# Layer 0's second gathered up pass: every chunk multiplied as three products of rounded parts

### Which function is being tuned?

```python
def peer_ffn(h, wq, subkeys, u_tab, v_tab):
    def block(hb):                                    # 128 tokens
        q = (hb @ wq).reshape(PEER_BLOCK, PEER_HEADS, 2, PEER_DK // 2)
        s = jnp.einsum('thpd,hpnd->thpn', q, subkeys)
        top_s, top_i = lax.top_k(s, PEER_TOPK)
        ...
        a = jax.nn.gelu(jnp.einsum('td,thkd->thk', hb, u_tab[idx]), approximate=False)
        return jnp.einsum('thk,thkd->td', (g * a).astype(hb.dtype), v_tab[idx])
```

### What does the change do?

`some_plain` answers no everywhere. So `highs_of` is 128 for the pass instead of 64, `per` is 1 instead of 2, and every chunk takes the split way: a rounding copy on ScalarE, a subtraction on VectorE, 24 matmuls. wS is then used as two buffers in turn instead of one, a slot of the ring comes free when the subtraction has read it, and the next tokens' columns are put into hP instead of hQ, which lay over wS's second buffer.

```diff
 def some_plain(layer, f):
 
-    return layer < DEPTH - 1 and f > first_block(layer)
+    return False
 
 
 def highs_of(layer, f):
     return PK // 2 if some_plain(layer, f) else PK
```

### Where does the old version spend its time?

The page is one execution under the profiler, slowest core; times in us unless marked ns, Lnnn a source line. Parts: engine busy times, 40 slices in busy tenths (PEclk is TensorE's granted clock), DMA queues, the critical chain, the costliest instruction groups (busy, mean ns, idle before and its releaser), DMA issues.

```text
span 4920.7 us, 75651 instructions
## 1 busy us (share of the span) xinstructions
PE 4554.3 (93%) x25798; PEld 3850.3 (78%) x25798; DVE 3127.9 (64%) x6247; ACT 1532.9 (31%) x2757; POOL 1839.6 (37%) x1918
## 2 busy tenths in 40 slices
PE   8889889999999987999999877899999978999997
PEld 6659778999989975666666565788899977888886
DVE  2663554767558866666666646555575775777777
ACT  2233441544422234000000133333253454233232
POOL 1110220000157767777776301022000045766742
PEclk9899999999999999999999997899999999999999
DMA  4331122656659982999999822212465734999997
GB/s 162 103 120 52 39 69 107 201 191 211 204 197 398 391 310 92 387 386 389 394 403 400 312 101 77 69 59 67 147 217 166 226 128 141 359 359 356 361 358 260
DMA packets 316700, 1103.74 MB, mean 224 GB/s; under 512 B 59393, under 2 KB 108673, under 8 KB 267873
## 3 DMA queue, kind: packets, MB, share of 16 engines
q1 hardware_dynamic: 165024, 648.09, 37.3%
q0 software_dynamic: 151488, 453.35, 24.5%
HBM read 1037.13 MB, written 62.03 MB: 223 GB/s over the span
## 4 chain that ended last, share of the span: by engine, by line
PE 75%; DVE 7%; POOL 6%; issue 5%; ACT 3%; DMA 2%; POOLq 1%; ACTq 0%; DVEq 0%; PEldq 0%; SPq 0%
PE PS L1352 18%; PE PS L1277 15%; PE PS L1361 9%; PE PS L1376 7%; PE PS L1222 6%; POOL arena L671 4%; PE PS L939 3%; PE PS L937 3%; PE PS L1180 3%; PE PS L1019 2%; DMA arena<-in_experts,arena 2%; PE PS L998 1%; PE PS L1259 1%; POOL arena L677 1%; POOLq L406 1%
## 5 line engine op out<-in xcount | busy, mean ns | idle before, releaser
L671 POOL DMA_INDIRECT arena<-hx,arena x768 | 825.1, 1074 | 603.0 <-POOLq L406 331.1
L1277 PE MATMUL PS<-hS,wS 128*128 128x256 f32 x7680 | 960.2, 286 | 34.2 <-ACT wS L1677 21.0
L1277 PEld LDWEIGHTS PS<-hS,wS 128*128 128x128 f32 x7680 | 940.3, 193 | 44.7 <-issue 18.8
L1352 PE MATMUL PS<-hS,ring 128*128 128x256 f32 x4096 | 927.3, 379 | 10.2 <-POOLq L406 10.2
L1352 PEld LDWEIGHTS PS<-hS,ring 128*128 128x128 f32 x4096 | 778.7, 190 | 173.8 <-issue 60.3
L2471 DVE SCALAR_TENSOR_TENSOR PS<-arena,PS 128x1024 f32<-128x1024 f32 x462 | 593.7, 1285 | 111.8 <-DMA arena<-in_experts,arena 99.4
L677 POOL DMA_INDIRECT arena<-in_experts,arena x465 | 461.2, 992 | 330.0 <-DVE PS L2471 217.9
L2501 DVE TENSOR_TENSOR wS<-ring,wS 128x1024 fp32r<-128x1024 f32 x320 | 391.7, 1224 | 290.4 <-ACT wS L1677 235.8
L2471 DVE SCALAR_TENSOR_TENSOR PS<-spare,arena,PS 128x1024 f32<-128x1024 f32 x300 | 386.1, 1287 | 132.3 <-DMA spare<-in_experts,arena 118.1
L1361 PE MATMUL PS<-ring,arena 128*128 128x512 f32 x1024 | 460.2, 592 | 0.0
L1795 ACT ACTIVATE arena<-PS 128x256 f32<-128x256 f32 x256 | 98.7, 385 | 1133.2 <-PE PS L1352 1133.2
(11 more groups left out here) (331 smaller groups left out, 6441.1 us busy)
## 6 DMA issues: line engine op xcount, KB each, us to landing
ring<-in_experts SPq DMA_DIRECT2D x256, 1024.0 KB
ring<-in_experts SPq DMA_DIRECT2D x384, 512.0 KB
ring<-in_wcat SPq DMA_DIRECT2D x80, 1024.0 KB
hx<-arena SPq DMA_DIRECT2D x384, 128.0 KB, 3.2
ring<-in_wq SPq DMA_DIRECT2D x40, 1024.0 KB
arena<-in_rpb POOLq DMA_DIRECT2D x96, 128.0 KB, 2.6
arena<-hx,arena POOLq DMA_INDIRECT x768, 6.3
arena<-xs POOLq DMA_DIRECT2D x20, 512.0 KB, 7.6
```

What stands on the lines that cost most here:

```text
L671: pool.indirect_dma_start(out=aX[n][:, k:k + 1], out_offset=None, in_=src, in_offset=bass.IndirectOffsetOnAxis(ap=at[:, k:k + 1], axis=0)) ...
L1277: mm = pe.matmul(bank[6 + c % 2][:, 0:PASS], u[:, k, :], hS[:, h, k, :], start=(part == 0 and k == 0), stop=(part == 2 and k == KD - 1))
L1352: mm = pe.matmul(bank[c % 2][:, 0:PASS], u[:, k, :], hS[:, 0, k, :].bitcast(F32), start=(k == 0), stop=(k == KD - 1))
```

### What were the times without the change?

| | |
|---|---|
| time, median of 3 runs | 4923.45 us (4921.53 to 4925.01) |
| the profiled execution | 4922.35 us, span 4920.7 us |
| busy: PE, DVE, POOL, ACT | 4554.3 us, 3127.9 us, 1839.6 us, 1532.9 us |
| layer 0's second pass, first product to last | about 1325 to 1812 us |

### Did it help?

Run time went up by 0.79%.

The kernel became slower: 4962.77 us (median of 9 runs, 4953.07 to 4975.3) against 4923.53 us (10 runs, 4917.22 to 4929.76) in runs beside each other. That is 1.0079 times the time before, 95% interval 1.0069 to 1.0089, or +39.2 us. The profiled execution of the changed kernel took 4967.85 us, its span is 4966.2 us.

The account below looks back on a forecast made before the run. The prediction took GpSimd's row chain to set the pace after chunk 15, hiding most of TensorE's gain. Adding 20 us for held issues, less some 5 us at the tail and from the second buffer, gave +15 us: 4938 us, range 4912 to 4960.

Parts of the forecast that it names:

- TensorE gains 0.57 us per chunk that is split instead of plain, but the row chain hides it: 64 chunks at 0.57 us would save TensorE 36 us; after chunk 15, GpSimd's 351 us row chain mostly hides 32 us.
- I put the new subtractions at 20 us more: After chunk 15, 56 added VectorE subtractions of 1.22 us lengthen GpSimd's chain of indirect DMA issues by 20 us.
- Some 5 us less at the tail and from the second buffer: At the pass's tail and from wS's second buffer, a saving of some 5 us, set against the 20 us.
- VectorE close to its limit at 3.2 us per chunk: After chunk 15, VectorE's own work comes to about 3.2 us per chunk, close to its limit.
- The strongest way to the other side: Row chain not lengthened, TensorE runs ahead in the queries' neighbourhood and the tail: saves about 15 us, 4908 us.

### Why was the prediction right on the direction and wrong on the size?

The forecast was 4938 us, 15 us more than before, in a range of 4912 to 4960 us. Measured were 4962.77 us, 39.2 us more.

**The main cause.** The kernel is 39.2 us slower since the 56 subtractions that the change adds behind the queries read both inputs from SBUF, and an indirect DMA issue of GpSimd that meets such an operation is held until it has ended. GpSimd fetches the value rows and activations of 128 rows beside this pass, a row chain of 256 issues, one right behind the other. They grew from 272.5 to 313.2 us with the same idle time in front of them, and the part of the pass behind the queries by 41.7 us. Shown by a pair of runs: the kernel before with 53 idle subtractions of the same size added took 4962.64 us with both inputs in SBUF and 4929.78 us with one of them in PSUM, beside 4923.92 us without them. Of the issues that met only such an added subtraction, 34 of 37 took more than 1.0 us in the first and none of 27 in the second. The changed kernel with one input of the added subtractions in PSUM took 4932.87 us.

**"TensorE gains 0.57 us per chunk that is split instead of plain, but the row chain hides it": right that it is hidden, but the row chain isn't alone in it.** With the added subtractions cut to 8 columns and TensorE making every chunk in 24 matmuls, the kernel took 4925.64 us, no less than before. But with 64 issues moved out of the chain besides, the pass got only 3 us shorter where the row chain as the only limit would have given 25 us: ScalarE then waited 47.5 us for chunks at 407 GB/s. The kernel before moved 389 GB/s in this stretch, so a second limit, that of the transfers, stood beside the chain, and the prediction doesn't have it. Little of TensorE's 36 us was ever to be had here.

**"I put the new subtractions at 20 us more": the step that failed.** The mechanism was the right one, the size half, and the prediction gives no reason for it. It had priced the subtractions and routing operations already there at some 30 us of held issues, which is right (30.8 us over 0.944 us for each of 256 issues), and took the 56 new subtractions as cheaper, some 0.36 us each. They cost 40.7 us, 0.73 us each; the 53 added to the kernel before cost 36 us in the chain's length, 0.69 us each. Twice as many subtractions cost more than twice as much, 71.5 us against 30.8 us. The lengths of the issues show where the rise lies: 28 more of them took 1.5 to 2.1 us, which is 27.3 us of the 40.7 us, and six took over 3 us, which is 13.3 us; those of 1.0 to 1.5 us cost as much as before. Those six began 0.02 us behind a subtraction with a second operation of two SBUF inputs right behind it, and were held through both. Why so many more issues meet a subtraction near its start, where it costs most, stays open.

**"Some 5 us less at the tail and from the second buffer": 2 us.** The part ahead of the queries got 2.3 us shorter. From the last row's issue to the start of the last GELU it was 15.4 us before and 16.1 us after.

**VectorE close to its limit at 3.2 us per chunk: true, but not what made the kernel slower.** With one input of the added subtractions in PSUM, VectorE works as long as in the changed kernel, and the time is 7 us above that with them cut to 8 columns. The row chain's issues are busy 9.4 us longer there (280.6 and 271.2 us) with the same 39.8 us idle in front of the row issues. So these 7 us too pass through held issues; whether VectorE's fullness decides how issues and subtractions meet was not separated. VectorE does become the limit once the chain is lighter: in the changed kernel with 64 issues moved out it is busy 135.7 of 140 us.

**The strongest way to the other side,** a row chain that isn't lengthened and a time of 4908 us, didn't come about even where the chain was not lengthened: 4925.64 us.

With 41 us in place of the 20 us, and 2 us in place of the 5 us, the prediction's sum gives the measured 39 us.

### What carries over to other kernels?

Ask of each VectorE operation that is added beside a stream of indirect DMA issues where its inputs are: two inputs in SBUF cost GpSimd about 0.7 us per 1.2 us operation here, one input in PSUM about 0.1 us. When an engine's rows show gaps of a fixed 0.3 us and hardly a wait for others, it sets the pace, whatever TensorE's busy share is; then price a change by what it does to that engine, and don't price the second half of such operations below the first: here it cost more. Before counting on a gain behind such a chain, look for the next limit too: here it was the transfers, at 389 GB/s before the change and 407 GB/s at most.

### What did the runs show of the hardware?

An indirect DMA issue of GpSimd takes 0.94 to 0.95 us undisturbed. Of those that began beside a 128x1024 subtraction of VectorE with both inputs in SBUF and nothing else, 53 of 58 were held, and nearly all held ones ended 0.81 to 0.85 us after the end of a VectorE operation with two SBUF inputs. Two such operations in a row held an issue through both in some cases (six issues of the changed kernel, 3.16 us) and through the first alone in others (1.95 us for the one at 1639.22 us in the kernel before); which of the two happens was not worked out. Operations of the same length with one input in PSUM (the row additions, 1.29 us, and the added subtractions, 1.22 us) held none of it up. VectorE's subtractions did not get longer beside the issues: 1.21 to 1.28 us each.

The Trainium skill, page SBUF — State Buffer, section Who interferes with whom, says that a VectorE instruction with two SBUF inputs contends with a GpSimd instruction that reads SBUF, the one that comes second being blocked until the first is done, and that one with at most one SBUF input, outside the two-port modes, doesn't. The traces agree, if an indirect issue, whose offsets lie in SBUF, counts as such a reader; only GpSimd's side of the blocking shows in them. The same section infers that `tensor_tensor` leaves descriptor generation alone; for these indirect issues it does not, 1.95 and 3.16 us against 0.95 us, and the measurement decides.
